# The output and residual norms of a decoder trunk: sums on every partition by one all-ones product

## What was changed

For the 8 norms in the middle (`NU <= i < NORM_END`), the sums are made by one product of a 128 x 128 tile of ones with the whole tile of partial sums, so that each partition holds the sums of all n tokens. The root goes to a free SBUF tile of that width (`squares[0]`, `squares_r[0]` or `h_squares[0]`), the reciprocal and the Newton step run on 128 x n, and the last step writes the result over the sums in PSUM, where the users read it. The spreading products of these norms are gone, and users wait for the last VectorE step instead. The norms of the input (`i < NU`) and the one behind the last product (`NORM_END`) stay as they are.

```diff
         def norm_sums(i, n):
             if i < NU:
                 return ssq[:, 3 * i:3 * i + 3]
+            if i < NORM_END:
+                return side[i % 2][:, 0:n]
             return side[i % 2][:, BANK - 4:BANK - 4 + len(norm_starts(n))]
+
+        def norm_root(i, n):
+            if NU <= i < NORM_END:
+                c = (i - NU) // 2
+                return (sums_of(c)[1] if (i - NU) % 2 == 0 else h_squares)[0][:, 0:n]
+            return roots[:, i % 2, 0, 0:len(norm_starts(n))]
+
+        def norm_ready(i):
+            return (s_newton, STEPS * (i + 1)) if NU <= i < NORM_END else (s_spread, i + 1 if i < NU else NU + 1)
...
                 pe.wait_ge(*norm_used(i - 2))
+                if i < NORM_END:
+                    nc.tensor.matmul(norm_sums(i, n), ones[:], src[:, 0:n], start=True, stop=True).then_inc(s_nsum, 1)
+                    return
                 for x, first in enumerate(norm_starts(n)):
...
-            during = {0: (lambda: after_sum(0), 4), 1: (lambda: after_spread(0), 1), 6: (lambda: before_sum(0), 4),
-                      7: (lambda: before_spread(0), 4)}
+            during = {0: (lambda: after_sum(0), 4), 6: (lambda: before_sum(0), 4)}
...
-            during_pair = {0: {3: lambda: after_sum(1)}, 1: {1: lambda: after_spread(1)},
-                           4: {7: lambda: before_sum(1)}, 5: {4: lambda: before_spread(1)}}
+            during_pair = {0: {3: lambda: after_sum(1)}, 4: {7: lambda: before_sum(1)}}
...
-                if i >= 2:
+                if 2 <= i < NU:
                     act.wait_ge(s_spread, i - 1)
-                nc.scalar.activation(roots[:, i % 2, 0, 0:len(norm_starts(n))], norm_sums(i, n), ACT.Sqrt, scale=1.0 / D,
+                nc.scalar.activation(norm_root(i, n), norm_sums(i, n), ACT.Sqrt, scale=1.0 / D,
                                      bias=eps[:]).then_inc(s_root, 1)
...
+                if n == 2 and x > 0:
+                    act.wait_ge(*norm_ready(norm_after_a(c - 1)))
...
             def newton(i, n):
 
-                many, before = len(norm_starts(n)), STEPS * i
-                r, e = roots[:, i % 2, 0, 0:many], roots[:, i % 2, 1, 0:many]
+                before, r = STEPS * i, norm_root(i, n)
+                e = rstd(i)[:, 0:n] if NU <= i < NORM_END else roots[:, i % 2, 1, 0:len(norm_starts(n))]
                 dve.wait_ge(s_root, i + 1)
                 nc.vector.reciprocal(r, r).then_inc(s_newton, 1)
...
-                nc.vector.scalar_tensor_tensor(out=r, in0=e, scalar=-3.0 * D, in1=r, op0=ALU.add,
+                nc.vector.scalar_tensor_tensor(out=e if NU <= i < NORM_END else r, in0=e, scalar=-3.0 * D, in1=r, op0=ALU.add,
                                                op1=ALU.mult).then_inc(s_newton, 1)
...
             def scaled(c, n):
                 dve.wait_ge(*freed(("out_a", c, n)))
-                dve.wait_ge(s_spread, norm_after_a(c) + 1)
+                dve.wait_ge(*norm_ready(norm_after_a(c)))
```

More of the change, by code:

```diff
@@ L795, in before_sum @@
                 norm_sum(norm_before_b(c), total[1], width(c), s_hadd, (KT - 1) * (c + 1))
[L797 to L801, removed]
             def y_ready(chunks, n):
@@ L846, in _ @@
                     kv(("v", 0, n, c), SLAB_VE + n,
-                       {(0, 0): lambda: after_spread(2), (KVH - 1, NCON - 2): lambda: before_sum(2)}.get((n, c)),
+                       {(KVH - 1, NCON - 2): lambda: before_sum(2)}.get((n, c)),
                        2 if n == 0 else 4)
@@ L855, in _ @@
                 product(("gate", n), SLAB_Z + n, rest_hi[:, :, queries], rest_lo[:, :, queries], QS,
-                        tq_ready if n == 0 else always, (lambda: before_spread(2)) if n == 1 else None, 3)
-            during_queries = {2: lambda: after_sum(3), 5: lambda: after_spread(3), 17: lambda: before_sum(3),
-                              20: lambda: before_spread(3)}
+                        tq_ready if n == 0 else always)
+            during_queries = {2: lambda: after_sum(3), 17: lambda: before_sum(3)}
             for p in range(PAIRS):
@@ L1173, in h_squares_of @@
                     act.wait_ge(s_nsum, norm_before_b(c - 1) - NU + 1)
+                if n == 2 and c > 0:
+                    act.wait_ge(*norm_ready(norm_before_b(c - 1)))
                 if n >= 3 or (c > 0 and n > 0):
@@ L1640, in keep_rstd @@
             def keep_rstd(c):
-                dve.wait_ge(s_spread, norm_before_b(c) + 1)
+                dve.wait_ge(*norm_ready(norm_before_b(c)))
                 r = rstd(norm_before_b(c))
@@ L2014, in _ @@
                 dve.wait_ge(*freed(("out_b", n)))
-                dve.wait_ge(s_spread, NORM_END + 1)
+                dve.wait_ge(*norm_ready(NORM_END))
                 nc.vector.tensor_tensor(out_f[:, n, :], out_f[:, n, :], rstd(NORM_END)[:, 0:QS],
```

## What the kernel has to compute

```python
def rms_norm(x, g):
    x32 = x.astype(jnp.float32)
    y = x32 * lax.rsqrt(jnp.mean(x32 * x32, axis=-1, keepdims=True) + EPS)
    return (y * g.astype(jnp.float32)).astype(x.dtype)

def conv_layer(x, past, g_pre, w_in, w_conv, w_out, g_post):
    h = rms_norm(x, g_pre)
    b_gate, c_gate, u_in, z = jnp.split(h @ w_in, 4, axis=-1)
    u = c_gate * u_in
    up = jnp.concatenate([past.astype(u.dtype), u], axis=1)
    y = b_gate * causal_short_conv(up, w_conv, T)
    out = (y * jax.nn.silu(z)) @ w_out
    return x + rms_norm(out, g_post), up[:, -(CONV_W - 1):]

# then, with D_MODEL = 1024, SEQ = 2048 and a batch of 8 single new tokens:
#   k, v = rope/split(rms_norm(h, kv_norm) @ w_kv)
#   q, z = rms_norm(h, b_norm_pre) @ b_w_in
#   out  = (mixed attention outputs * silu(z)) @ b_w_out
#   y    = h + rms_norm(out, b_norm_post)
```

## Where the time went without the edit

| | |
|---|---|
| median time | 1006.44 us |
| the profiled execution's own time | 1009.33 us |
| its span (slowest core; cores 1002.8 to 1007.5) | 1007.5 us |
| TensorE products, busy | 974.1 us, 97% |
| TensorE weight loads, busy | 957.2 us, 95% |
| VectorE busy | 445.6 us, 44% |
| ScalarE busy | 325.6 us, 32% |
| GpSimd busy | 243.5 us, 24% |
| chain that ended last | PE 83%, DVE 6%, DMA 5%, ACT 2%, issue 2% |
| granted TensorE clock, mean of the cores | 0.992 to 0.996 |

### One profiled run, no edit

The page is one execution under the profiler, slowest core; times in us unless marked ns, Lnnn a source line. Parts: engine busy times, 40 slices in busy tenths (PEclk is TensorE's granted clock), DMA queues, the critical chain, the costliest instruction groups (busy, mean ns, idle before and its releaser), DMA issues.

```text
span 1007.5 us, 15670 instructions; the slowest of 8 cores (1002.8 to 1007.5 us)
## 1 busy us (share of the span) xinstructions
PE 974.1 (97%) x6410; PEld 957.2 (95%) x6410; DVE 445.6 (44%) x828; ACT 325.6 (32%) x572; POOL 243.5 (24%) x244
## 2 busy tenths in 40 slices
PE   5999999999999999999999999999998999999995
PEld 5999999999999999999999999999998999987785
DVE  4774031130320320310311467768868984445554
ACT  4633020021111111110211256556544444226662
POOL 0034122123032131131231212264314543210001
PEclk9999999999999999999999999999999999999898
DMA  8963022021112020020110376524276883899311
GB/s 256 284 224 102 21 57 98 22 63 49 43 43 70 21 91 22 26 87 21 64 49 21 118 223 213 188 64 134 79 230 165 232 231 108 245 295 198 129 44 43
DMA packets 50312, 117.71 MB, mean 117 GB/s; under 512 B 5504, under 2 KB 30208, under 8 KB 49440
## 3 DMA queue, kind: packets, MB, share of 16 engines
q1 hardware_dynamic: 45264, 105.44, 35.9%
q10 hardware_dynamic: 4976, 11.26, 3.5%
HBM read 102.65 MB, written 18.61 MB: 120 GB/s over the span
## 4 chain that ended last, share of the span: by engine, by line
PE 83%; DVE 6%; DMA 5%; ACT 2%; issue 2%; SPq 1%; POOL 1%; DVEq 0%; ACTq 0%
PE acc L696 17%; PE acc L700 17%; PE acc L698 17%; PE acc L674 9%; PE acc L676 9%; PE acc L675 9%; DMA mask<-masks 3%; DVE w_lo L1475 1%; DMA w_raw<-slabs 1%; PE mixed L998 1%; DVE total L1595 1%; ACT w_hi L1042 1%; DMA table<-table_rest 1%; PE side L967 1%; PE side L726 1%
## 5 line engine op out<-in xcount | busy, mean ns | idle before, releaser
L696 PE MATMUL acc<-con_hi,w_hi 128*128 128x384 f32 x728 | 210.4, 338 | 0.0
L700 PE MATMUL acc<-con_hi,w_lo 128*128 128x384 f32 x728 | 209.6, 337 | 0.0
L698 PE MATMUL acc<-con_lo,w_hi 128*128 128x384 f32 x728 | 209.4, 337 | 0.0
L1475 DVE TENSOR_TENSOR w_lo<-w_raw,w_hi 128x1024 fp32r<-128x1024 f32 x110 | 145.5, 1328 | 65.6 <-ACT w_hi L1042 65.4
L1042 ACT ACTIVATE w_hi<-w_raw 128x1024 fp32r<-128x1024 f32 x110 | 116.3, 1059 | 172.3 <-PE acc L700 80.6
L674 PE MATMUL acc<-rest_hi,w_hi 128*128 128x258 f32 (+5 forms) x472 | 141.3, 299 | 5.2 <-DVE w_lo L1475 5.2
L676 PE MATMUL acc<-rest_hi,w_lo 128*128 128x258 f32 (+5 forms) x472 | 139.8, 296 | 0.0
L675 PE MATMUL acc<-rest_lo,w_hi 128*128 128x258 f32 (+5 forms) x472 | 139.3, 295 | 0.0
L698 PEld LDWEIGHTS acc<-con_lo,w_hi 128*128 128x128 f32 x728 | 133.5, 188 | 0.0
L700 PEld LDWEIGHTS acc<-con_hi,w_lo 128*128 128x128 f32 x728 | 133.5, 188 | 0.0
L696 PEld LDWEIGHTS acc<-con_hi,w_hi 128*128 128x128 f32 x728 | 132.3, 188 | 0.0
(11 more groups left out here) (196 smaller groups left out, 1394.1 us busy)
## 6 DMA issues: line engine op xcount, KB each, us to landing
w_raw<-slabs SPq DMA_DIRECT2D x110, 512.0 KB, 4.6
x_rows<-x_rows SPq DMA_DIRECT2D x13, 512.0 KB, 14.3
mask<-masks SPq DMA_DIRECT2D x16, 320.0 KB, 10.4
x_sb<-x_t SPq DMA_DIRECT2D x3, 1536.0 KB, 10.3
out_moved<-cache ACTq DMA_DIRECT2D x8, 511.8 KB, 4.7
scratch_y<-conv SPq DMA_DIRECT2D x21, 192.0 KB, 4.1
scratch_q<-rot SPq DMA_DIRECT2D x24, 129.0 KB, 4.7
q_stage<-scratch_q SPq DMA_DIRECT2D x3, 1032.0 KB, 8.9
```

The costliest lines, as they stand in the source:

```text
L696: nc.tensor.matmul(out, w_hi[b][:, k, :], hi[:, k, :], start=(k == 0), stop=False)
L698: nc.tensor.matmul(out, w_hi[b][:, k, :], lo[:, k, :], start=False, stop=False)
L700: last = nc.tensor.matmul(out, w_lo[slab % RING][:, k, :], hi[:, k, :], start=False, stop=(k == KT - 1))
L1475: nc.vector.tensor_tensor(w_lo[i % RING][:], w_raw[i % RING][:], w_hi[i % SPLIT][:].bitcast(F32), ALU.subtract).then_inc(s_wlo, 1)
```

## On the chip

Change in run time: +0.49%.

The changed kernel takes 1010.48 us (median of 5 runs, 1009.99 to 1011.41), the kernel before 1006.32 us in the runs beside it. The ratio is 1.0049, with a 95% interval of 1.0038 to 1.0060: slower by about 4 to 6 us. The forecast was 1010.5 us.

What follows compares the result with a forecast made beforehand. TensorE was taken to set the pace (97% busy), with VectorE joining the chain of waits at the last wide norms. The terms -4.3 + 3.6 + 3.7 + 1 = +4.0 us gave 1010.5 us, range 1002.5 to 1016.0.

Steps and rivals of the forecast that it cites:

- The reciprocal decides: VectorE's wide norm steps: the reciprocal, about 10 ns a column, takes 3.3 to 4.2 us for 384 columns.
- TensorE gives back 0.5 us or a little more a norm: TensorE's stream: two wide passes replace twelve short ones per 384-token norm, giving back about 4 us over the eight.
- The third chunk's two norms stand on the chain: VectorE, third chunk: the first norm pushes back TensorE's awaited sum by about 3.6 us, the second costs about 3.7 more.
- The early norms fall into idle time: VectorE, norms ahead of the third chunk: their longer steps fall into idle time and add nothing to the sum.
- The last chunk's norms may add 1 us: VectorE, last chunk: its wide norms, among busy rope work, may add 1 us.
- the wait forecast for its fifth piece: Queries' split: the piece, ready about 1 us early, is delayed by the third chunk's second norm, costing about 3.7 us.

## Afterwards

### Why the prediction was right in its number, and wrong in one of its steps

**The main cause.** The kernel got 4.2 us slower (1006.32 to 1010.48 us, ratio 1.0049, 1.0038 to 1.0060) because VectorE's reciprocal now runs over 384 columns, 2.55 us instead of 0.17, in three of the eight norms (the second chunk's second and the third chunk's two) that stand on a chain of VectorE and ScalarE work. TensorE waits for this chain between 691 and 734 us, and that stretch got 7.9 us longer. With the reciprocal of all eight norms replaced by a maximum of the same width (0.56 us; the norms' values are then others) and nothing else touched, the kernel took 1004.3 us, ratio 0.9977 (0.9963 to 0.9990). With those three norms alone made in the old way and the other five in the new way it took 1005.2 us, ratio 0.9983 (0.9974 to 0.9993).

**The reciprocal decides: right, and somewhat smaller.** The prediction named it as the dear step and sized it from 151 ns for one column and 172 for three, about 10 ns a column, at 3.3 to 4.2 us for 384 columns. It took 2.55 us, 6.3 ns a column, where an add of 384 columns takes 0.57 us. Two points two columns apart gave the sign of a slope, but too steep a one. The Trainium skill, VectorE: DVE Perf Modes, section "First, the fixed hardware budget", says that the reciprocal is an iterative divide with a repeat count of 8 on the same pipeline; no run here shows the repeats, but this trace fits them in that a column costs 6.3 ns, against about 1.1 of an elementwise maximum. The whole norm got 3.6 us longer (4.35 against 0.78), not 4.3 to 5.2.

**TensorE gives back 0.5 us or a little more a norm: right in kind, somewhat too small.** The prediction put it at 4.3 us over the eight norms. The wide sum costs the stream what the six short passes of the old sum cost: in the new kernel, the second product behind the sum starts 0.99 us after the last one ahead of it (617.73 to 618.72 us, two product steps of 0.17 us among them), so 0.65 us, against 0.68 us worked out in the same way before. So the spreads, which are gone, are the gain: 0.7 to 1.1 us each for 384 tokens and 0.45 for 224, read in the same way on core 3 of before. Up to 691 us the changed kernel was 2.2 us ahead on average over the cores, with the wait at 655 us already paid; with the maximum in place of the reciprocal that wait was gone and it was 3.6 us ahead.

**The third chunk's two norms stand on the chain: right.** They were to cost 3.6 and 3.7 us. Made in the new way alone, they cost 5.1 to 5.2 us in the stretch from 691 to 734 us on every core, or some 6.3 us with the two spreads that are gone from it added back (my estimate, from 0.6 and 0.7 us), and 6.4 us in time (ratio 1.0064, 1.0040 to 1.0088).

**"The early norms fall into idle time": this step failed.** The prediction put the first two chunks' four wide norms at nothing. Two of them delay TensorE.

- The second chunk's second norm, which has its reciprocal at 690.5 us, pushes the splits, the slab's preparation and the adds of two following slabs back, until TensorE waits 2.5 us for the partial sums at 710 us. With the third chunk's two norms back in the old way and this one still new, that wait and 3.6 us of the stretch (average of the cores) stayed, and the kernel took 1.0008 (0.9992 to 1.0025) of the time before; with this one back too, the stretch was that of before.
- The first chunk's second norm has its reciprocal at 647.9 us and pushes the adds back in the same way, and TensorE waits 1.0 us at 655 us. That wait was absent with the maximum in place of the reciprocal, and with only the third chunk's two norms new; no run puts this norm back alone.

VectorE was busy for 11.2 of the 14 us from 690 us on in the kernel before; the idle pieces between waits are not slack when what follows them is a chain.

**The last chunk's norms may add 1 us: they added less.** Between 734 and 818 us the kernel gained 0.6 us, where the two spreads of this chunk that are gone come to about 0.9 us (0.45 each).

So the number held partly by luck, two errors against others: a reciprocal taken as too long and a last chunk charged with 1 us stood for two norms of the first chunks that were put at nothing, and TensorE's gain was taken as too small.

**What was not forecast, and did not matter.** In the changed kernel TensorE's granted clock falls to 0.50 behind its long waits: on three cores behind that of 2.5 us at 710 us, on all eight behind the next, of 2.7 to 4.3 us. It did not set the time. The stretch is 7.8 to 8.1 us longer on every core; the five that kept the full clock behind the first wait only waited longer at the second (4.2 to 4.3 us instead of 2.7 to 3.0). With TensorE kept busy by ten idle products ahead of each of the two sums, three cores kept 1.00 behind both, and waited 2.6 us for the next input where the others waited 1.0; the kernel took 1013.2 us, ratio 1.0059 (1.0045 to 1.0072). VectorE's chain and not TensorE's rate sets when that input is ready. Moving the Newton steps of the third chunk's second norm behind the queries' split, which removes the wait forecast for its fifth piece, left the time as it was (ratio 1.0041, 1.0027 to 1.0055): the wait went over to the next slab's remainder.

**What stays open.** In the traces the stretch from 818 us on, with the attention in it, is 1.4 to 3.6 us shorter in every variant than in the one profiled execution of the kernel before, also where it is entered earlier than there. No run was made for it. Up to 818 us the changed kernel is 5.1 us behind, its median 4.2 us; where the difference goes is not shown.

### What to carry to other kernels

Before you widen a step from a few columns to a full row to save a product, price each of its operations at that width by its own slope, a reciprocal first of all, and not by what an add costs. Then look for the work on that engine which follows within one or two slabs: on an engine that is 80% busy with a chain, a delay of 3.6 us is not absorbed by the idle pieces that the profile shows. A mixed form is worth a look: the five norms that are not on the chain of the long waits, made in the new way, gave 0.17%, and one of these five still costs TensorE a wait of 1.0 us.

### What the runs showed of the hardware

- VectorE's reciprocal in float32: 0.151 us for 1 column, 0.171 for 3, 1.545 for 224 and 2.55 for 384 on 128 partitions, 6.3 ns a column; an elementwise maximum took 0.56 us for 384 and, in one of its two instances of 224, 0.38 us (0.94 in the other), 1.1 ns a column from the shorter one.
- A plain float32 product of 128x128 weights and 384 columns is two instructions and takes about 0.65 us out of a stream of fp32r products, as much as six passes of one column each with their own weight loads (0.68 us).
- Behind the same wait TensorE's granted clock fell to 0.50 on some cores and stayed at 1.00 on others: behind the wait of 2.5 us at 710 us it fell on three of eight cores, behind the next (2.7 to 4.3 us) on all eight. It stayed at 0.50 for 3 to 7 us and came back to 1.00. The Trainium skill, TensorE: Matmul & The Clock Gate, section "What's actually happening", has the gate at either half or full rate by how busy TensorE has been; the windows here agree, with 0.50 and 1.00 and means between the two where a window holds both.
- A clock at half rate cost nothing measurable while another engine's chain set the pace: the cores with and without it behind the wait at 710 us lost the same 7.8 to 8.1 us.
